# A decoder layer's projections from v to the output product: tokens as the stationary operand, 512 weight columns moving, weight pieces of two rows of 128

## The edit

From h 16 on (v, the two gates, both projections, the output product) every product has the tokens as the stationary operand and 512 weight columns moving; a weight piece is now two rows of 128 by 512 columns instead of eight rows by 128 columns. A pair of half blocks fills two PSUM banks, one for each 128 tokens. The gates and the mix are then held by tokens, so the mix is turned by 16 transposes (`turn_mix`) before it is split. The residual is added in halves of 512 columns instead of quarters. The diff, without renamed buffers, new semaphores and the bank numbers of the router:

```diff
--- before.py
+++ after.py
@@ -89,6 +89,9 @@
         land = [at(f"land{i}", 16 * i, [P, KT, 512]) for i in range(LAND)]
         w_hi = at("w_hi", 32, [P, PIECES, KT, P], f32r)
         w_lo = at("w_lo", 48, [P, PIECES, KT, P], f32r)
+
+        w_hi_rows = at("w_hi_rows", 32, [P, PIECES, 2, 512], f32r)
+        w_lo_rows = at("w_lo_rows", 48, [P, PIECES, 2, 512], f32r)
         xc = at("xc", 64, [P, KT, T])
         sx = at("sx", 72, [P, KT, T])
         sa = at("sa", 80, [P, KT, T])
@@ -102,7 +105,7 @@
         v_sb = at("v_sb", 184, [P, 4 * D])[:, :].rearrange("p (t c) -> p t c", t=TT)[:, :, 0:D]
         z_x, z_gate = at("z_x", 128, [P, KT, T]), at("z_gate", 136, [P, KT, T])
-        z_gr, z_ga = at("z_gr", 144, [P, KT, T]), at("z_ga", 152, [P, KT, T])
+        z_gr, z_ga = at("z_gr", 144, [P, TT, D]), at("z_ga", 152, [P, TT, D])
         o_lo = at("o_lo", 128, [P, KT, T], f32r)
         xs = at("xs", 168, [P, TT, D])
         rot = [at("rot_q", 144, [ROPE, H, T]), at("rot_k", 152, [ROPE, H, T])]
...
@@ -250,6 +254,22 @@
             with eng.If(most > SLOTS):
                 with eng.Fori(1, PASSES, 1) as p:
                     body(p)
+
+        def by_row(q):
+            return 2 * 16 <= q
+
+        def piece(q):
+
+            u, p = q // PIECES, q % PIECES
+            if by_row(q):
+                return land[u % LAND][:, 2 * p:2 * p + 2, :]
+            return land[u % LAND][:, :, p * P:(p + 1) * P]
+
+        def split_to(q, hi):
+            p = q % PIECES
+            if by_row(q):
+                return (w_hi_rows if hi else w_lo_rows)[:, p]
+            return (w_hi if hi else w_lo)[:, p]
         block = ctx.enter_context(nc.Block())
@@ -463,32 +483,57 @@
                         last = mm(to, w_lo[:, b, k, :], src_hi[:, k, :], start=False, stop=k == KT - 1)
                 last.then_inc(filled, 1)
-            def natural(h, bank, src_hi, src_lo, mixing=False):
-
-                b = (2 * h) % PIECES
-                for t in range(TT):
...
+            def by_rows_of(h, bank, src_hi, src_lo, mixing=False, between=None):
+
+                for c in range(2):
+                    q = 2 * h + c
+                    p = q % PIECES
+                    ks = (2 * p, 2 * p + 1)
+                    end = p == PIECES - 1
+                    pe.wait_ge(hi_ready, q + 1)
+                    if mixing:
+                        pe.wait_ge(mixhi_ready, p + 1)
+
+                    def times_hi(t, src):
+                        rows = slice(t * P, (t + 1) * P)
+                        for k in ks:
+                            mm(ps[:, bank + t, :], src[:, k, rows], w_hi_rows[:, p, k % 2, :],
+                               start=k == 0 and src is src_hi, stop=False)
+
+                    def times_lo(t):
+                        rows = slice(t * P, (t + 1) * P)
+                        for k in ks:
+                            last = mm(ps[:, bank + t, :], src_hi[:, k, rows], w_lo_rows[:, p, k % 2, :],
+                                      start=False, stop=k == KT - 1)
+                        return last
+
+                    if mixing:
+                        for t in range(TT):
+                            times_hi(t, src_hi)
+                        pe.wait_ge(mix_ready, p + 1)
+                        for t in range(TT):
+                            times_hi(t, src_lo)
+                        pe.wait_ge(lo_ready, q + 1)
+                        for t in range(TT):
+                            last = times_lo(t)
+                    elif end:
+                        for t in range(TT):
+                            times_hi(t, src_hi)
+                            times_hi(t, src_lo)
+                            if t == 0:
+                                pe.wait_ge(lo_ready, q + 1)
+                            last = times_lo(t)
+                            if t == 0 and h >= 32:
+                                last.then_inc(first_half, 1)
+                    else:
+                        for t in range(TT):
+                            times_hi(t, src_hi)
+                            times_hi(t, src_lo)
+                        pe.wait_ge(lo_ready, q + 1)
+                        for t in range(TT):
+                            last = times_lo(t)
+                    if c == 0 and between:
+                        between()
                 last.then_inc(filled, 1)
             def lru_gates(j):
@@ -545,12 +590,14 @@
                 if h == 19:
                     scores(0)
                     scores(1)
-                pe.wait_ge(evicted, h + 1)
-                natural(h, h % 4, x_hi, x_lo)
+                if h % 2 == 0:
+                    pe.wait_ge(evicted, h + 2)
+                by_rows_of(h, h // 2 % 2 * 2, x_hi, x_lo)
             for i in range(H):
                 h = 20 + i
-                pe.wait_ge(evicted, h + 1)
-                transposed(h, h % 4, x_hi, x_lo)
+                if h % 2 == 0:
+                    pe.wait_ge(evicted, h + 2)
+                by_rows_of(h, h // 2 % 2 * 2, x_hi, x_lo)
                 transpose_p(i)
                 if i + 2 < H:
                     scores(i + 2)
@@ -559,20 +606,35 @@
             pe.wait_ge(hglo_ready, 1)
             for h in range(28, 32):
-                pe.wait_ge(evicted, h + 1)
-                transposed(h, h % 4, hg_hi, hg_lo)
+                if h % 2 == 0:
+                    pe.wait_ge(evicted, h + 2)
+                by_rows_of(h, h // 2 % 2 * 2, hg_hi, hg_lo)
                 if h == 28:
                     times_v(H - 1)
+
+            def turn_mix(b):
+
+                pe.wait_ge(mixr_done, 4)
+                pe.wait_ge(mixsum_ready, 2 * b + 2)
+                for j in (2 * b, 2 * b + 1):
+                    for c in range(2):
+                        for t in range(TT):
+                            last = nc.tensor.transpose(ps[:, j, c * T + t * P:c * T + (t + 1) * P],
+                                                       z_ga[:, t, (2 * j + c) * P:(2 * j + c + 1) * P], ident[:, :])
+                    last.then_inc(mixT_filled, 1)
+
             pe.wait_ge(o_ready, H)
             for h in range(32, 36):
-                transposed(h, 4 + h % 4, o_hi, o_lo)
+                by_rows_of(h, 4 + h // 2 % 2 * 2, o_hi, o_lo)
+                if h == 34:
+                    turn_mix(0)
             def transpose_x1(n):
-                pe.wait_ge(x1_ready, n + 1)
+                pe.wait_ge(x1_ready, n // 2 * 2 + 2)
                 for c in range(2):
                     for t in range(TT):
-                        last = nc.tensor.transpose(ps[:, 4 + n, c * T + t * P:c * T + (t + 1) * P],
+                        last = nc.tensor.transpose(ps[:, n, c * T + t * P:c * T + (t + 1) * P],
                                                    x_sb[:, t, (2 * n + c) * P:(2 * n + c + 1) * P], ident[:, :])
                 last.then_inc(x1T_filled, 1)
@@ -584,22 +646,25 @@
                     pe.wait_ge(x1T_last, 1)
                 for t in range(TT):
                     for k in (2 * n, 2 * n + 1):
-                        last = mm(ps[:, 4 + t, 0:N_E], x1T[:, k, t * P:(t + 1) * P], rw[:, k, :],
+                        last = mm(ps[:, t, 0:N_E], x1T[:, k, t * P:(t + 1) * P], rw[:, k, :],
                                   start=n == 0 and k == 0, stop=n == 3 and k == KT - 1)
                 if n == 3:
                     last.then_inc(lg_filled, 1)
-            for n in range(4):
-                pe.wait_ge(mixr_done, n + 1)
-                natural(36 + n, n, mix_hi, mix_lo, mixing=n == 0)
-                if n >= 1:
-                    transpose_x1(n - 1)
-                if n == 2:
-                    pe.wait_ge(rw_scaled, 1)
-                    logits(0)
+            def turn_first_x1():
+                transpose_x1(0)
+                transpose_x1(1)
+
+
+            by_rows_of(36, 4, mix_hi, mix_lo, mixing=True, between=lambda: turn_mix(1))
+            by_rows_of(37, 4, mix_hi, mix_lo, mixing=True)
+            by_rows_of(38, 6, mix_hi, mix_lo, between=turn_first_x1)
+            pe.wait_ge(rw_scaled, 1)
+            by_rows_of(39, 6, mix_hi, mix_lo, between=lambda: logits(0))
             logits(1)
+            transpose_x1(2)
+            transpose_x1(3)
             logits(2)
-            transpose_x1(3)
             def open_y(t):
@@ -848,21 +913,20 @@
                     act.wait_ge(w_landed[u % LAND], 16 * (u // LAND + 1))
                 if q >= PIECES:
                     act.wait_ge(filled, (q - PIECES) // 2 + 1)
-                A(w_hi[:, q % PIECES], land[u % LAND][:, :, (q % PIECES) * P:(q % PIECES + 1) * P],
-                  ACT.Copy).then_inc(hi_ready, 1)
-
-            v_quarter = v_sb[:, :, :].rearrange("p t (c n) -> p c t n", c=4)
+                A(split_to(q, True), piece(q), ACT.Copy).then_inc(hi_ready, 1)
             def evict(h):
                 act.wait_ge(filled, h + 1)
-                bank = ps[:, h % 4, :].rearrange("p (c t) -> p c t", c=2)
```

(158 more changed lines are left out.)

## The computation

```python
# x (1, 256, 1024) float32; one layer
xn = rms_norm(x, norm_mix_g)
z = xn @ w_in                                   # 1024 x 7168
rnn_x, rnn_gate, q, k, v, g_rnn, g_attn = jnp.split(z, splits, axis=-1)
xc = causal_depthwise_conv(rnn_x, conv_w, conv_b)
hr = rg_lru(xc, ...)
y_rnn = (hr * jax.nn.gelu(rnn_gate)) @ w_proj_rnn            # 1024 x 1024
y_attn = moba_attention(rotary(q), rotary(k), v) @ w_proj_attn   # 1024 x 1024, 8 heads of 128
mixed = jax.nn.sigmoid(g_rnn) * y_rnn + jax.nn.sigmoid(g_attn) * y_attn
x = x + mixed @ w_out                                        # 1024 x 1024
x = x + moe_ffn(rms_norm(x), ...)      # top 4 of 32 experts, w_gu 1024 x 2048, w_down 1024 x 1024 each
return rms_norm(x, norm_final_g)
```

## Where the time went without the edit

| | before |
|---|---|
| median of 3 runs | 1201.31 us (1197.14 to 1201.37) |
| profiled execution | 1194.23 us, span 1192.5 us |
| TensorE busy | 1127.0 us, 95% |
| VectorE, ScalarE busy | 348.5 us (29%), 218.6 us (18%) |
| HBM read | 447.48 MB, 376 GB/s over the span |

### One profiled run, no edit

The page is one execution under the profiler, slowest core; times in us unless marked ns, Lnnn a source line. Parts: engine busy times, 40 slices in busy tenths (PEclk is TensorE's granted clock), DMA queues, the critical chain, the costliest instruction groups (busy, mean ns, idle before and its releaser), DMA issues.

```text
span 1192.5 us, 17260 instructions
## 1 busy us (share of the span) xinstructions
PE 1127.0 (95%) x7486; PEld 575.5 (48%) x7486; DVE 348.5 (29%) x667; ACT 218.6 (18%) x359; POOL 5.4 (0%) x20
## 2 busy tenths in 40 slices
PE   8999999999999999999999999999999999999996
PEld 8999999994333333333333333333333333333332
DVE  6737974645121111111111111111111221111112
ACT  5558556444000000000000000000000000000002
POOL 1000000000000000000000000000000000000000
PEclk9999999999999999999999999999999999999999
DMA  9645556697999999999999999999999999999995
GB/s 266 228 142 165 206 213 228 237 390 312 420 427 432 429 430 431 431 431 431 431 429 433 429 433 429 433 426 433 428 430 430 422 430 431 431 430 430 430 428 239
DMA packets 47995, 449.70 MB, mean 377 GB/s; under 512 B 6352, under 2 KB 9488, under 8 KB 30224
## 3 DMA queue, kind: packets, MB, share of 16 engines
q1 hardware_dynamic: 47392, 447.70, 90.3%
q10 hardware_dynamic: 416, 0.83, 0.4%
q0 software_dynamic: 144, 0.52, 0.1%
HBM read 447.48 MB, written 1.05 MB: 376 GB/s over the span
## 4 chain that ended last, share of the span: by engine, by line
PE 53%; DMA 43%; DVE 2%; issue 1%; ACT 1%; SPq 0%; DVEq 0%; ACTq 0%
DMA dn<-in_w_down 34%; PE ps L687 14%; PE ps L708 13%; DMA gu<-in_w_gu 7%; PE ps L459 5%; PE ps L463 5%; PE ps L460 5%; DMA dn_last<-in_w_down 2%; PE ps L661 2%; PE ps L627 1%; PE ps L478 1%; PE ps L483 1%; PE ps L479 1%; PE ps L675 1%; DVE w_lo L1113 0%
## 5 line engine op out<-in xcount | busy, mean ns | idle before, releaser
L687 PE MATMUL ps<-gu,xg 128*64 128x512 f32 x2048 | 449.1, 596 | 7.1 <-DMA gu<-in_w_gu 7.0
L687 PEld LDWEIGHTS ps<-gu,xg 128*64 128x64 f32 x2048 | 144.1, 137 | 310.0 <-issue 296.8
L708 PE MATMUL ps<-dn,actT 128*64 128x512 f32 x992 | 223.4, 597 | 39.2 <-DMA dn<-in_w_down 39.1
L1405 DVE TENSOR_SCALAR g<-ps 128x512 f32<-128x512 f32 x32 | 22.1, 692 | 667.5 <-PE ps L687 667.5
L708 PEld LDWEIGHTS ps<-dn,actT 128*64 128x64 f32 x992 | 67.1, 137 | 186.3 <-issue 117.7
L1113 DVE TENSOR_TENSOR w_lo<-land,w_hi 128x1024 fp32r<-128x1024 f32 x80 | 94.5, 1219 | 56.5 <-ACT w_hi L851 56.3
L459 PE MATMUL ps<-x_hi,w_hi 128*128 128x256 f32 x384 | 96.6, 289 | 1.1 <-DVE x_lo L1120 1.1
L460 PE MATMUL ps<-x_lo,w_hi 128*128 128x256 f32 x384 | 94.4, 283 | 0.0
L851 ACT ACTIVATE w_hi<-land 128x1024 fp32r<-128x1024 f32 x80 | 80.1, 1052 | 48.3 <-PE ps L463 32.7
L459 PEld LDWEIGHTS ps<-x_hi,w_hi 128*128 128x128 f32 x384 | 73.5, 191 | 2.1 <-issue 1.3
L460 PEld LDWEIGHTS ps<-x_lo,w_hi 128*128 128x128 f32 x384 | 73.6, 192 | 0.1
(11 more groups left out here) (258 smaller groups left out, 831.9 us busy)
## 6 DMA issues: line engine op xcount, KB each, us to landing
gu<-in_w_gu SPq DMA_DIRECT2D x54, 4096.0 KB, 28.2
dn<-in_w_down SPq DMA_DIRECT2D x62, 2048.0 KB, 25.1
gu<-in_w_gu SPq DMA_DIRECT2D x20, 2048.0 KB, 13.6
land<-in_w_in SPq DMA_DIRECT2D x13, 2048.0 KB, 8.4
land<-in_w_proj_rnn SPq DMA_DIRECT2D x2, 2048.0 KB, 9.2
land<-in_w_proj_attn SPq DMA_DIRECT2D x2, 2048.0 KB, 10.1
land<-in_w_out SPq DMA_DIRECT2D x2, 2048.0 KB, 7.9
dn_last<-in_w_down SPq DMA_DIRECT2D x1, 2048.0 KB, 27.5
```

Source lines behind the costliest of these rows:

```text
L687: last = mm(ps[64 * h:64 * h + 64, 4 + c, :], xg[:, k * SLOTS:(k + 1) * SLOTS], gu[par][m // 2][:, m % 2 * 2 + r, c * D + h * HALF:c * D + ...
L708: last = mm(ps[64 * h:64 * h + 64, bank, :], src[:, j, half * SLOTS:(half + 1) * SLOTS], dn[half][:, j, h * HALF:(h + 1) * HALF], start=ha ...
L1405: V.tensor_scalar(by_rows(g1[:, :]), by_columns(ps[:, 4, :]), LIMIT, None, ALU.min).then_inc(glu_ready, 1)
```

## Expected

TensorE was taken to bound the dense stage and DMA the experts: 11 us saved by width, less 1.8 us for transposes and 0.5 us waiting, about 8.8 us in sum; forecast 1192.5 us, range 1185 to 1200.

## On the chip

New time over old: 0.9954, so close to no change.

The changed kernel takes 1191.59 us (1189.18 to 1197.39, 19 runs) and the kernel before, beside it, 1196.66 us (1195.1 to 1201.74, 19 runs). The ratio is 0.9954, 95% interval 0.9941 to 0.9967: 5.5 us faster, 4 to 7 by the interval (5.1 by the two medians). The forecast was a gain of 8.8 us, and a time of 1192.5 us. Six of the 19 runs of the kernel before lie near 1201.5 us and five of the changed kernel's at 1194.9 to 1197.4 us, these five with a mean granted clock of 0.990 to 0.993 where the other fourteen have 0.994 to 0.996.

A forecast was written before the change was run, and what follows sets the result against it.

The forecast's parts named there:

- The step that failed: Dense stage: 576 products of 512 columns at 0.217 to 0.226 us replace 1152 of 256; 11 us saved.
- The transposes of the mix: Dense stage, TensorE: 16 added transposes of the mix at 0.11 us each cost 1.8 us.
- Waiting for the second half of the mix: Dense stage: 0.5 us of added waiting, as VectorE makes the mix in four long steps behind a split.
- VectorE's pace in the attention: Dense stage: TensorE sets the pace, busy all 40 us from 80 to 120 us; VectorE busy 28 us.
- The shift reaches the end: From dense stage to experts: the DMA-bound stream starts with TensorE's first expert, so the 8.8 us reaches the end whole.
- The strongest other side: Half blocks: TensorE waits for new ScalarE/VectorE order or landings, 0.5 us in each of 24; 1204 us; slower 0.06.

The follow-up runs named there:

- a second set: The changed kernel run again with nothing edited, against the kernel before: 1191.06 us, ratio 0.994 (0.9918 to 0.9962).

## Afterwards

### Why the prediction was right in direction and range, and its gain too large

- **Main cause: the fixed cost of a product.** With 512 columns moving, a product costs 0.2267 us (2.72 us for 12); two of 256 columns cost 0.240 us (1.92 us for 16): 0.0133 us saved for each. In the four half blocks of the attention projection the 192 old products took 23.0 us, and the 96 new ones, without the eight transposes among them, 21.8 us: 0.0125 us for each. For all 576 that is 7.2 to 7.7 us. The kernel with the width alone taken back, all else of the change kept, started its first expert 5.7 us later than the changed kernel (280.66 against 274.98 us) and took 1195.52 us against 1191.59.
- **The step that failed: the size of that term.** The prediction took 0.22 us for a product that no row showed, from two neighbours: the experts' products (0.217 us, 64 stationary columns) and half of an fp32 product of the output's opening (0.22 us). It counted 11 us (by its own 0.22 us it would be 11.5), where 7.2 to 7.7 came. The two widths now give a straight line: (0.2267 - 0.120)/256 = 0.417 ns a column, which is one column per cycle at 2.4 GHz (the granted clock there is 1.00), and 0.0133 us fixed for each product with its weight load. The prediction's own upper bound of 0.226 us, close to 0.120 us plus 256 more columns, was the right one and would have given 8 us. The Trainium skill, in "TensorE: Matmul & The Clock Gate", section "Back-to-back issue gap", gives N/2.4 + 2.5 ns for the gap of an isolated product, 216 ns at 512 columns. The part per column agrees with this trace; the fixed part measured here is five times as large, and the measurement decides.
- **The transposes of the mix: right.** Forecast 1.8 us on TensorE's path. Done twice they moved the first expert by 1.7 us.
- **Waiting for the second half of the mix: didn't come.** Forecast 0.5 us. In the trace TensorE goes from the first piece of the output product straight into the transposes at 241.0 us, with no wait ahead of them or behind.
- **VectorE's pace in the attention: missed.** The prediction took TensorE as the pace of the whole dense stage, from a stretch (80 to 120 us) that ends about where the change begins (112 us). From 112 to 150 us VectorE works almost without a gap (35.5 of 38 us in the kernel before), and TensorE already waited 1.0 us for the softmax of head 1. With faster products it waited 2.0 us there, and reached head 1 only 0.6 us earlier than before, of which 0.4 us was there at 112 us already: the six half blocks from v on should have given 1.9 us and gave 0.2. With VectorE's 2.3 us product of the gate moved behind that softmax the wait was gone, everything behind it came 2.2 us earlier, and the kernel took 1188.14 us.
- **Given back at the router.** Two waits of 0.8 us for the turned residual became one of 0.3, and the wait for the router's mask went from 1.3 to 1.0 us. The prediction didn't count these 1.6 us.
- **The sum at the first expert:** 7.2 to 7.7 us for the width, less 1.7 for the transposes, less about 1.3 for the longer waits in the attention (1.0 and 0.3), plus 1.6 at the router, plus 0.4 by which the changed kernel was ahead at 112 us: 6.2 to 6.7 us, against 6.3 measured. Nothing of the change lies ahead of 112 us, so that 0.4 is a difference between two executions. The missed VectorE wait and the missed gain at the router nearly cancel, by luck. What is left of the difference to the forecast 8.8 us is the width, 3.3 to 3.8 us too much, eased by the wait for the mix that didn't come (0.5) and by that 0.4.
- **The shift reaches the end: right.** The weights of the third expert are loaded only as the first expert's products free their buffers. DMA stands still around that expert's start in both kernels (share 0.02 from 280.0 to 285.5 us before and from 275.0 to 279.5 us after) and is full from there on, with 411 GB/s in the 20 us from 286.3 us before and from 280.0 us after. A delay of TensorE by 30 us ahead of the first expert made the kernel 28.5 us longer. The intervals of the measured gain, 4 to 7 us and in a second set 5 to 10, hold the 6.3 us. A delay of 5 us, which gave 3.2 us by the medians, was too small to tell.
- **Luck in the time.** The forecast 1192.5 us lies within 1 us of the measured 1191.59, but it was 8.8 us taken off a median of three runs, 1201.31 us. Beside the changed kernel the kernel before took 1196.66 us (19 runs), 4.7 us less, and this more than hid what the forecast gain had too much (3.3 to 3.7 us).
- **The strongest other side,** 0.5 us of new waits in each of 24 half blocks, didn't happen: from 112 us to the first expert TensorE's waits sum to 3.8 us, all in the attention's first heads and at the router, against 4.1 in the kernel before.

### What to carry to other kernels

A wider moving operand saved the fixed cost of a product here and nothing else: take the price of the width that the trace has, add the columns at one per cycle, and multiply by the number of products that go away; don't borrow the price from products of another type or of narrower weights. Before counting a saving on the busiest engine, look in the same stretch for the engine behind it: one that works without a gap, and for which the first already waits, takes the saving back until its work is moved. In a kernel with a stage bound by DMA, ask which event starts that stream; here it was the first product of the first expert, and a shift of it by 30 us was worth 28.5 us at the end.

### What the runs showed of the hardware

- An fp32r product with 128 stationary columns and its weight load has a fixed part of 13.3 ns beyond one column per cycle (120 ns at 256 columns and 226.7 at 512, granted clock 1.00). The weight load of 128 columns takes 192 ns in fp32r and 98 ns in bf16. The Trainium skill, in "TensorE: Matmul & The Clock Gate", section "Weight-path perf modes — Fast Weight Load (FWL) and DoubleRow", has fast weight load only for types other than FP32, which fits these two numbers. Whether the slower load causes the 13.3 ns wasn't tested.
- In the profiled execution of the kernel with the gate's product moved, the granted clock was 1.00 from 260 to 268 us, fell to half of full speed behind 268 us, which is the 1.2 GHz level, and was back at 1.00 from 280 us. TensorE had been busy for 6.59 of the 8 us ahead of the gather, with no wait longer than 1 us. In the same 8 us ahead of its own gather (262.25 to 270.25 us) the changed kernel was busy for 6.58, and the kernel before from 268.5 to 276.5 us for 5.72, and both kept 1.00: what TensorE did there doesn't tell the executions apart. The fall cost 3.1 us in the gather and bias (7.8 against 4.7) and 1.8 us in the first expert's 64 products (15.77 against 13.95), 4.9 us in all; the execution took 1194.66 us, 6.5 us more than the median of its kernel.
